# The row of c on all partitions: by a transfer, in place of a product with ones

### What is the reference?

```python
def reference(x, c, ada_w, ada_b, norm1_g, w_in, ...):
    c_act = jax.nn.silu(c)
    mod = jnp.einsum('bd,de->be', c_act, ada_w[l]) + ada_b[l]
    shift1, scale1, gate1, shift2, scale2, gate2 = jnp.split(mod, N_MOD, axis=-1)
    h = modulate(rmsnorm(x, norm1_g[l]), shift1, scale1)
    proj = jnp.einsum('bsd,de->bse', h, w_in[l])
    ...
```

### What does the change do?

The host lays out `cb`, the row c repeated on 128 partitions (128 x 1024 float32). It is loaded into `c_row` as the first transfer of the queue, and ScalarE applies SiLU to `c_row` in place, ahead of the SiLU on the column form. The diagonal tiles, the two products and the two copies go, and with them the wait ahead of the load of `x_first`.

```diff
         def _(sp):
+            sp.dma_start(c_row[:, :], cb).then_inc(s_cb, 16)
             sp.dma_start(first_sb[:, :], first).then_inc(s_first, 16)
...
-                if chunk == ("x", 1):
-
-                    sp.wait_ge(s_crowps, 2)
...
         def _(act):
             a_ = nc.scalar
+            act.wait_ge(s_cb, 16)
+            a_.activation(c_row[:, :], c_row[:, :], ACT.Silu).then_inc(s_crow, 1)
             act.wait_ge(s_first, 16)
             a_.activation(c_act[:, :], c_("c"), ACT.Silu).then_inc(s_cact, 1)
             act.preload_act_table_set("natural_log_exp_and_others")
-            for h in range(2):
-                act.wait_ge(s_crowps, h + 1)
-                a_.activation(c_row[:, 512 * h:512 * h + 512], ps[:, KP + h, :], ACT.Identity).then_inc(s_crow, 1)
...
-            dve.wait_ge(s_cact, 1)
-            for k in range(KT):
-                v_.tensor_scalar(c_diag[:, k, :], ident, c_act[:, k:k + 1], None, ALU.mult).then_inc(s_diag, 1)
-            dve.wait_ge(s_crow, 2)
+            dve.wait_ge(s_crow, 1)
...
             pe.wait_ge(s_fill, 4)
-            for h in range(2):
-                pe.wait_ge(s_diag, 4 * h + 4)
-                t_.matmul(ps[:, KP + h, :], ones[:, :], flat(c_diag[:, 4 * h:4 * h + 4, :]), start=True,
-                          stop=True).then_inc(s_crowps, 1)
             mean_squares(0)
             mean_squares(1)
...
+    cb = np.ascontiguousarray(np.broadcast_to(np.asarray(i["c"]).reshape(D), (P, D)))
```

More of the change, by code:

```diff
@@ L116, with hybrid_layer @@
 RING1 = 16
-def hybrid_layer(nc, w, xb, xo, first, par, tab, g2b, pw, out):
+def hybrid_layer(nc, w, cb, xb, xo, first, par, tab, g2b, pw, out):
     with ExitStack() as ctx:
@@ L189, in hybrid_layer @@
         win_b = at("win_b", [P, GROUPS, OWN], F32, win_at + 4 * GROUPS * OWN)
-        c_diag = at("c_diag", [P, KT, P], F32, norm_at)
         osq = at("osq", [P, PAIRS * Q], F32, norm_at)
@@ L227, in hybrid_layer @@
         s_fill, s_setup, s_cact = sem("fills_done"), sem("constants_ready"), sem("c_act_ready")
-        s_diag, s_crowps, s_crow = sem("c_diagonals_ready"), sem("c_row_in_psum"), sem("c_row_ready")
+        s_cb, s_crow = sem("c_rows_in"), sem("c_row_ready")
         s_adasum, s_g2sum = sem("modulation_summed"), sem("gate2_summed")
@@ L1347, in lay_out @@
     first = np.concatenate([col(i["c"]), np.eye(P, dtype=np.float32)], 1)
-    return w, first, par, tab, g2b, pw
+    cb = np.ascontiguousarray(np.broadcast_to(np.asarray(i["c"]).reshape(D), (P, D)))
+    return w, cb, first, par, tab, g2b, pw
 def core_arrays(n, xT, par, tab):
@@ L1368, in build_program @@
     n_w = sum(c[0] != "x" for c in STREAM)
-    shapes = {"w": (n_w, P, CH), "xb": (NB - 1, P, CH), "xo": (P, KT, OWN), "first": (P, FIRST_END), "par": (P, PAR_END),
+    shapes = {"w": (n_w, P, CH), "cb": (P, D), "xb": (NB - 1, P, CH), "xo": (P, KT, OWN), "first": (P, FIRST_END), "par": (P, PAR_END),
               "tab": (P, TAB_END), "g2b": (P, D), "pw": (P, GROUPS, P)}
@@ L1378 @@
     from concourse.bass_utils import run_bass_kernel_spmd
-    w, first, par, tab, g2b, pw = lay_out(inputs)
+    w, cb, first, par, tab, g2b, pw = lay_out(inputs)
     xT = np.ascontiguousarray(np.asarray(inputs["x"])[0].T)
@@ L1383 @@
         xb, xo, par_n, tab_n = core_arrays(n, xT, par, tab)
-        maps.append({"w": w, "xb": xb, "xo": xo, "first": first, "par": par_n, "tab": tab_n, "g2b": g2b, "pw": pw})
+        maps.append({"w": w, "cb": cb, "xb": xb, "xo": xo, "first": first, "par": par_n, "tab": tab_n, "g2b": g2b,
+                     "pw": pw})
     nc = bacc.Bacc("TRN2", target_bir_lowering=False, num_devices=CORES)
```

### What does the profiler show before the change?

One profiled execution on the slowest core, in us unless ns is written; L12 is line 12 of the kernel. 1 busy time (PEld: TensorE's weight loads), 2 busy tenths in 40 slices (PEclk: granted clock), 3 DMA queues, 4 the chain that ended last, 5 costly groups with the idle time before them and its releaser, 6 DMA issues.

```text
span 384.2 us, 5507 instructions; the slowest of 8 cores (378.4 to 384.2 us)
## 1 busy us (share of the span) xinstructions
PE 328.5 (85%) x1957; PEld 290.5 (76%) x1957; DVE 248.3 (65%) x450; ACT 165.4 (43%) x368; POOL 182.7 (48%) x145
## 2 busy tenths in 40 slices
PE   3408677996994969979699999999999999999995
PEld 1406445994883857868487898999999999999994
DVE  2388996388499593968949141489668664544644
ACT  4234434454654345445517443544434243342440
POOL 2384452329793947959188942695027340000001
PEclk9999988999896997989799999888888888888888
DMA  6995589968235334140001999999999999960001
GB/s 185 323 329 199 194 292 297 329 241 290 93 109 165 112 102 157 46 188 2 0 0 33 326 312 337 326 351 326 313 316 350 331 322 305 329 245 0 2 1 55
DMA packets 22490, 79.07 MB, mean 206 GB/s; under 512 B 2496, under 2 KB 3392, under 8 KB 22464
## 3 DMA queue, kind: packets, MB, share of 16 engines
q1 hardware_dynamic: 22464, 78.74, 61.8%
HBM read 78.20 MB, written 0.52 MB: 205 GB/s over the span
## 4 chain that ended last, share of the span: by engine, by line
PE 57%; DVE 21%; ACT 7%; issue 5%; POOL 5%; DMA 3%; SPq 0%; DVEq 0%; ACTq 0%
PE ps L1052 25%; PE ps L1277 9%; DVE tnorm L760 7%; DVE ring L838 7%; PE ps L1064 5%; PE ps L1027 4%; PE ps L1065 4%; PE ps L1066 4%; DMA x_own<-xo 3%; DVE modc L786 3%; POOL loss_lo L481 2%; DVE act_lo L767 2%; ACT sq L526 2%; POOL later L488 1%; PE ps L1288 1%
## 5 line engine op out<-in xcount | busy, mean ns | idle before, releaser
L1052 PEld LDWEIGHTS ps<-h,ring 128*128 128x128 f32 x672 | 93.0, 221 | 1.7
L1052 PE MATMUL ps<-h,ring 128*128 128x130 f32 x672 | 93.1, 307 | 0.0
L1064 PE MATMUL ps<-wkv_hi,act_hi 128*128 128x512 f32 x128 | 57.9, 453 | 28.7 <-DVE act_lo L767 15.6
L838 DVE SCALAR_TENSOR_TENSOR ring<-ring,c_row 128x1024 f32<-128x1024 f32 x40 | 62.2, 1578 | 9.4 <-DMA ring<-w 5.6
L1064 PEld LDWEIGHTS ps<-wkv_hi,act_hi 128*128 128x128 f32 x128 | 27.4, 214 | 38.0 <-DVE act_lo L767 16.5
L1065 PE MATMUL ps<-wkv_lo,act_hi 128*128 128x512 f32 x128 | 55.6, 434 | 0.0
L1066 PE MATMUL ps<-wkv_hi,act_lo 128*128 128x512 f32 x128 | 55.0, 430 | 0.0
L966 DVE SCALAR_TENSOR_TENSOR cgate<-ps,params,cgate 128x128 f32<-128x128 f32 x44 | 15.4, 350 | 37.6 <-ACT cgate L715 36.8
L715 ACT ACTIVATE cgate<-ps,params 128x128 f32<-128x128 f32 x22 | 10.0, 456 | 60.3 <-PE ps L1052 57.4
L465 POOL TENSOR_TENSOR wkv_lo<-ring,wkv_hi 128x1024 fp32r<-128x1024 f32 x8 | 20.6, 2574 | 28.8 <-ACT wkv_hi L563 28.8
L334 POOL TENSOR_TENSOR out_rows<-out_rows,x_rows 128x256 f32<-128x256 f32 x2 | 1.6, 816 | 68.0 <-DVE out_rows L1004 68.0
(11 more groups left out here) (147 smaller groups left out, 627.9 us busy)
## 6 DMA issues: line engine op xcount, KB each, us to landing
ring<-w SPq DMA_DIRECT2D x134, 512.0 KB, 12.3
w_query<-w SPq DMA_DIRECT2D x4, 512.0 KB, 10.0
x_odd<-xb SPq DMA_DIRECT2D x4, 512.0 KB, 4.4
x_later<-xb SPq DMA_DIRECT2D x2, 512.0 KB, 4.9
x_own<-xo SPq DMA_DIRECT2D x1, 584.0 KB, 10.6
tables<-tab SPq DMA_DIRECT2D x1, 519.0 KB, 14.1
x_first<-xb SPq DMA_DIRECT2D x1, 512.0 KB, 7.2
gate_b<-g2b SPq DMA_DIRECT2D x1, 512.0 KB, 6.1
```

Source lines behind the costliest of these rows:

```text
L838: v_.scalar_tensor_tensor(out=src, in0=src, scalar=1.0, in1=c_row[:, :], op0=ALU.mult, op1=ALU.mult, accum_out=mod_sum[:, n:n + 1]).then_i ...
L1052: mm = t_.matmul(dst, raw(chunk, k), moving(k), start=(k == 0), stop=(k == KT - 1))
L1064: t_.matmul(dst, hi, wkv_hi[:, k, cols], start=(k == 0), stop=False)
```

### How long did it take before?

| what | before |
|---|---|
| device time, median of 3 runs (lowest to highest) | 367.42 us (367.18 to 370.7) |
| span of the profiled execution, slowest core (all cores) | 384.2 us (378.4 to 384.2) |
| TensorE busy | 328.5 us, 85% |
| VectorE busy | 248.3 us, 65% |
| ScalarE busy | 165.4 us, 43% |
| GpSimd busy | 182.7 us, 48% |
| moved by transfers | 79.07 MB, mean 206 GB/s |
| chain that ended last | TensorE 57%, VectorE 21%, ScalarE 7%, issue 5%, GpSimd 5%, transfers 3% |

### Faster or slower?

Change in run time: +0.44%.

The changed kernel takes 368.79 us (median), the kernel before 367.38 us in the same comparison: a ratio of 1.0044, 95% interval 1.0025 to 1.0063. It is slower by 1.6 us (0.0044 x 367.4), a small difference, but clear of the scatter.

The account below looks back on a forecast made before the run. In the first 14 us the kernel waits for data, with the transfer engines full from 5 us; the added transfer delays x_own by 1.6 to 1.8 us and removals return nothing: 367.4 + 1.8 = 369.2 us, range 367.0 to 371.6.

Parts of the forecast that it names:

- The size: Start of the kernel: 524,288 more bytes first in the queue, at 330 and 288 GB/s, push x_own back 1.6 to 1.8 us.
- The issue that was to be hidden: Front of the queue: the new transfer's issue slot, 0.46 us, is hidden behind the transfers.
- The removed work beside the chain: Diagonals, products and copies, over by 8.8 us, and x_first's wait until 8.21 us: removing them returns nothing.
- x_own as the opening of the chain: First 14 us: the chain of waits opens with x_own's transfer, 10.57 us, landing at 13.18 us; squares and their mean follow.
- after 13 us computation only waits on computation: After the opening loads, the chain is computation waiting on computation, so x_own's shift was taken to reach the end.
- the shift reaches the end: From 13 us to the kernel's end: x_own's delay is carried through, 367.4 + 1.8 = 369.2 us.
- The feared contention: Early loads: x_first and ring loads, issued about 4 us earlier, delay x_own some 3 us more: 372 us; over 1% slower, 0.13.

### Why was the prediction right, and where its reading fell short?

**The main cause.** The change costs 1.6 us because 512 KB more stand at the front of the one queue, ahead of the tokens and of the second key/value chunk, in a stretch where the transfer engines are the limit. The cost goes with the place of the bytes: with the transfer taken out the kernel took 0.9978 of the time before, with it put behind the second key/value chunk 1.0000, in front without use 1.0026, in front as in the change 1.0044, and twice in front 1.0078. The second key/value chunk was split at 16.2 us in the kernel before, at 16.7 to 16.9 in the kernels with nothing added ahead of it, at 18.2 to 18.4 with 512 KB ahead and at 20.4 with 1 MB. The delay is kept: at the first `loss_hi`, in the attention, the four kernels with nothing added ahead stand at 83.5 to 83.7 us in the mean of the cores, the three with 512 KB ahead at 85.2 to 85.9, and the one with 1 MB ahead at 87.2. The TensorE clock does not part the two kernels in this stretch: from 20 to 34 us, after nothing but the means of squares on TensorE since 9 us, its mean granted value is 1.00 (2.4 GHz) on three cores and 0.51 to 0.63 (for the most part 1.2 GHz) on five, before as after.

The page "DMA: Bandwidth & Descriptors" of the Trainium skill says, in its section "Queues, rings and completion order", that each transfer engine takes the descriptors of a queue in the order of its ring. By that, bytes in front delay all that follow and bytes behind delay nothing ahead of them; the runs agree, with splits at 18.2 and 16.8 us.

**The size: right, as far as it can be told.** The prediction took 1.6 to 1.8 us, 524,288 bytes at 330 and 288 GB/s, carried to the end in full, and so came to 369.2 us; 368.79 was measured. The change cost 1.6 us, two transfers in front 1.4 us each, the second of the two 1.2 us, and the transfer 1.8 us between the two kernels that differ in it alone; but 2.4 us between the changed kernel with it and without it (there with other numbers in `c_row`), and 2.4 us when put into the kernel before, in part by the wait told of below. The ratios have intervals of 0.6 to 1.0 us to either side, so the agreement to a tenth is in part luck. In the traces, for each 512 KB (before to after, without to with the transfer, one to two), x_own came 1.6 to 1.9 us later, the second split 1.5 to 2.1, and the first `loss_hi` 1.7 to 2.0.

**The issue that was to be hidden: no price seen.** The prediction held the issue slot of the new transfer, 0.46 us, hidden behind the transfers. x_own was issued that much later (3.05 us in place of 2.59 on core 6) and came 1.6 to 1.9 us later, against 1.6 to 1.8 by the bytes; no run separates the slot from the bytes.

**The removed work beside the chain: the conclusion held, the reading did not.** The prediction said that the diagonals, the products, the copies and the wait lie beside the chain, from the slowest core alone. On five of eight cores they lay in it: the small first load, the diagonals (0.89 us to the first half on core 6), the products (3.76 us) and then the issue of the held loads at 8.48 us led up to the second key/value chunk. That they gave nothing back by the first `loss_hi` has another reason than the one named: the chunk waits for the transfer engines, not for its issue. With the wait alone dropped it was issued at 4.85 us and split at 16.90, against 8.48 and 16.58 us, and the kernel took 1.0010 (0.9986 to 1.0033) of the time before. What the chain of waits showed as a chain through the products was a second condition that was met too early to matter.

**x_own as the opening of the chain: true of the core shown, not of the changed kernel.** x_own did come later, by 1.9 us in the mean of the cores (squared at 14.2 in place of 12.4 us). But after the change the second key/value chunk ends the wait on seven of eight cores, because GpSimd's part of its split stands ahead of the sum of squares. Both are behind the same bytes, so the sum came out alike. With this falls the step that after 13 us computation only waits on computation: on core 6 the chain waits for a load that lands at 16.6 us before and at 18.1 after. What was drawn from it, that the shift reaches the end, held: 1.7 us at the first `loss_hi`, 1.6 us in the time.

**The feared contention: did not come.** The prediction's way to 372 us was that x_first and the next loads, issued about 4 us earlier, would hold x_own back by some 3 us. With the wait dropped and nothing else changed, x_first was issued at 4.0 us in place of 8.1 and x_own squared at 12.4 us, as before.

**What the removed wait does do.** With the transfer put into the kernel before, which keeps products and wait, the time rose to 1.0066. There the small load stands behind the transfer, the products end at 11.8 us on core 7, and the queue falls to 253 GB/s between 13 and 18 us where the kernel before has 328. On four cores, where the rate falls to 242 to 263 GB/s, the second key/value chunk is split at 18.8 to 19.7 us, on the other four, at 360 to 376 GB/s, at 16.9 to 17.8. So dropping the wait brings nothing measurable without the transfer, and dropping it together with the products spares the changed kernel that idle stretch; by the ratios this is 0.8 us, which the intervals (1.0025 to 1.0063 and 1.0051 to 1.0082) do not quite part.

**What stays open.** Without the transfer the changed kernel is 0.8 us faster than the kernel before (0.9959 to 0.9997), with no earlier landing in its trace. By the spans of all eight cores, in the runs behind the ratios, the gain is 0.4 us (363.15 against 363.52 us in the mean), and with the wait alone dropped there is a loss of 0.4 us (363.49 against 363.08). Whether what the change removes gives a few tenths back, by the products, or whether this comes from the other numbers in that kernel's `c_row` or from scatter, was not settled: no run without the products and without the transfer has the right numbers in `c_row`. So 1.6 us is the net of the change; that of the transfer alone may be somewhat more.

### What carries over to other kernels?

Where a kernel starts by waiting for its loads, the price of a new load is about its bytes over the rate of the queue, and it is paid by every load behind it: put it behind what the chain needs first, or make the data on the chip from a small load, as the kernel before did on engines that were idle anyway. A load that is issued late is not a late load as long as the queue is full; look at the rate of the stretch before an issue wait is counted as a gain. Read the chain of waits on several cores, not only on the slowest, since two waits that end within a microsecond of each other change places from core to core.

### What did the runs show of the hardware that was not expected?

- The rate of the queue drops for about 1 us shortly after its start, in every kernel: to 31 to 106 GB/s from 4 to 5 us with nothing added in front, and to 84 to 134 GB/s from 5 to 6 us with cb in front (means of the eight cores). In stretches of 1 us the rate of the kernel before is 151, 151, 102 and 314 GB/s from 2 to 6 us, and that of the changed kernel 222, 307, 260, 118 and 259 GB/s from 2 to 7 us. By 18 us the changed kernel has moved 4.66 MB and the kernel before 4.52 MB, so only 0.14 MB of the further 0.52 MB came on top. Why the rate drops was not tested.
- The issue of a transfer takes longer a few microseconds into the program, with several outstanding. On core 6 of the changed kernel the first six take 0.37 to 0.46 us each, the seventh 1.01 and the eighth 0.74; with the transfer twice, x_own's took up to 2.24 us (core 2). In the kernel before, x_first's, after its wait, took 0.33. Whether the number outstanding sets this, or the drop in rate at the same time, no run separates.
